# GLA's order of work and banks, the gating MLP's v two tiles ahead, six front-end tiles in flight

## What was changed

- **GLA.** q goes to bank 4, k stays in bank 1, and the gate projections take bank 1 and bank 4 behind them, with new waits on VectorE's gate products of two blocks back. VectorE makes the gates of block j - 1 between the second and third state update of block j, and the scan comes last in the block. ScalarE makes the two Exps of the decays behind the evictions of v and of the transposed k, just ahead of the first gate. POOL interleaves state copies and gate products, and issues weight DMAs behind them.
- **Gating half.** v runs two tiles ahead in three pairs of banks (`v_bank`); the spatial matmuls have banks 6 and 7. The norm's weight is loaded once as a row `gB` over 128 partitions (a DMA of 512 KB) and multiplied in VectorE's scaling of v, which now covers both halves; the bias is then added by two instructions of 128x512. ScalarE has no eviction of v any more. The matching row of `vrows` is no longer loaded.
- **Front end.** Six tiles in flight in place of four (NF), statistics five ahead in place of three (FLEAD). In the last output ScalarE also evicts two tiles ahead: tiles 0 and 1 before the loop, then m + 2 in step m.

The diff, cut to its core, in the order of the file (SyncE, POOL, TensorE, ScalarE, VectorE):

```diff
--- before.py
+++ after.py
+NF = 6
+FLEAD = 5
...
-        even_xf = [cv([D], F32) for _ in range(4)]
+        even_xf = [cv([D], F32) for _ in range(NF)]
...
     def n_front(self, F, i):
-        return 16 * (4 * F + i // 4 + 1)
+        return 16 * (F * len(range(i % NF, NT, NF)) + i // NF + 1)
...
-        for i in range(4):
+        for i in range(NF):
...
-        k = i % 4
-        if i >= 4:
-            e.wait_ge(s.p_tr, NT * F + i - 3)
+        k = i % NF
+        if i >= NF:
+            e.wait_ge(s.p_tr, NT * F + i - NF + 1)
...
-            self.sp_front(e, F, 3)
+            for i in range(3, NF):
+                self.sp_front(e, F, i)
         for m in range(NT):
             if m + 2 < NT:
                 load(m + 2)
-            if F is not None and m + 4 < NT:
-                self.sp_front(e, F, m + 4)
+            if F is not None and m + NF < NT:
+                self.sp_front(e, F, m + NF)
...
+        for j in range(-1, 16):
...
+                    if j >= 1 and i in (1, 2):
+                        y(j - 1, i - 1)
+            if j % 4 == 0 and j // 4 + 1 < 4:
+                for n in ("qk", "gv", "gg"):
+                    self.wload(e, (n, b, j // 4 + 1))
+            if j == 4:
+                self.owload(e, self.d["odd_out_w"][0:1024, :], 4 + 2 * b)
+        y(15, 0)
+        y(15, 1)
...
+            elif i >= 3:
+                e.wait_ge(s.d_vn, r - 2)
             for hf in range(2):
-                if r >= 2:
-                    e.wait_ge(s.d_vn if hf == 0 else s.a_vn, r - 1)
-                pb = banks[4 * ((i + 1) % 2) + hf]
+                pb = banks[self.v_bank(i) + hf]
...
+            e.wait_ge(s.d_vn, r + 1)
             for gq in range(2):
-                e.wait_ge(s.d_vn if gq == 0 else s.a_vn, r + 1)
-                if r >= 2:
-                    e.wait_ge(s.d_z, 2 * (r - 2) + gq + 1)
+                if r >= 1:
+                    e.wait_ge(s.d_z, 2 * (r - 1) + gq + 1)
                 for hq in range(4):
                     hh = 4 * gq + hq
-                    mm = e.matmul(banks[4 * ((i + 1) % 2) + 2 + gq][:, hq * 128:(hq + 1) * 128],
-                                  self.vn[i % 2][:, hh * 128:(hh + 1) * 128], self.wTm[:, hh, :], start=True, stop=True)
+                    mm = e.matmul(banks[6 + gq][:, hq * 128:(hq + 1) * 128], self.vn[i % 2][:, hh * 128:(hh + 1) * 128],
+                                  self.wTm[:, hh, :], start=True, stop=True)
                 mm.then_inc(s.p_z, 1)
         V1(0)
+        V1(1)
         for i in range(NT):
-            if i + 1 < NT:
-                V1(i + 1)
+            if i + 2 < NT:
+                V1(i + 2)
...
+    def v_bank(self, i):
+
+        return 2 * ((i + 2) % 3)
...
-            if rg > 0:
-                e.wait_ge(s.d_q, rg)
             if r >= 2:
-                e.wait_ge(s.d_gg, 2 * rg - 2)
+
+                e.wait_ge(s.d_gg, 2 * rg - 3)
+            elif r == 1:
+                e.wait_ge(s.d_k, rg)
             self.pe_proj(e, banks[1], w[:, :, 128:256], tg).then_inc(s.p_k, 1)
 
         def q(r):
             rg, tg = 16 * b + r, r % NG
             w = block("qk", r)
-            e.wait_ge(s.d_k, rg + 1)
-            self.pe_proj(e, banks[1], w[:, :, 0:128], tg).then_inc(s.p_q, 1)
+            if r >= 2:
+                e.wait_ge(s.d_gg, 2 * rg - 2)
+            elif r == 1:
+                e.wait_ge(s.d_q, rg)
+            elif b == 0:
+                e.wait_ge(s.a_gb, 8)
+            self.pe_proj(e, banks[4], w[:, :, 0:128], tg).then_inc(s.p_q, 1)
...
-            if v2 == 1:
-                e.wait_ge(s.d_q, jg + 2 if j < 15 else jg + 1)
-            if jg > 0:
+            if j < 15:
+
+                e.wait_ge(s.d_k if v2 == 0 else s.d_q, jg + 2)
+            else:
                 e.wait_ge(s.d_gg, 2 * jg - 1 + v2)
-            self.pe_proj(e, banks[4 if v2 == 0 else 1], w[:, :, v2 * 128:(v2 + 1) * 128], tg).then_inc(s.p_gg, 1)
+            self.pe_proj(e, banks[1 if v2 == 0 else 4], w[:, :, v2 * 128:(v2 + 1) * 128], tg).then_inc(s.p_gg, 1)
...
+                self.act_evac(e, 3, 0)
+                self.act_evac(e, 3, 1)
             for m in range(NT):
                 if b == 0:
-                    if m + 3 < NT:
-                        self.act_stats(e, 3, m + 3)
-                    self.act_evac(e, 3, m)
+                    if m + FLEAD < NT:
+                        self.act_stats(e, 3, m + FLEAD)
+                    if m + 2 < NT:
+                        self.act_evac(e, 3, m + 2)
...
-        def V1(i):
-            r = NT * b + i
-            ss = self.ss[i % 2]
+        for i in range(NT):
+            r, k = NT * b + i, i % 3
+            ss, rstd = self.vss[:, 2 * k:2 * k + 2], self.vrs[:, k:k + 1]
...
-            e.wait_ge(s.a_rs, 2 * r + 2)
-            if r >= 2:
-                e.wait_ge(s.p_z, 2 * (r - 2) + 2)
-            e.activation(self.vn[i % 2][:, 512:1024], banks[4 * ((i + 1) % 2) + 1][:, :], AF.Copy, scale=rstd[:, 0:1]
-                         ).then_inc(s.a_vn, 1)
-        V1(0)
-        for i in range(NT):
-            if i + 1 < NT:
-                V1(i + 1)
-            V2(i)
+            e.activation(rstd, rstd, AF.Exp, scale=-0.5).then_inc(s.a_rs, 1)
...
-            if j + 2 < 16:
-                rg = jg + 2
-                e.wait_ge(s.d_B, rg + 1)
-                if rg >= 2:
-                    e.wait_ge(s.d_k, rg - 1)
-                    e.wait_ge(s.d_q, rg - 1)
-                    e.wait_ge(s.q_dec, rg - 1)
-                e.activation(self.Ei[rg % 2], self.Bc, AF.Exp, scale=1.0 / 16).then_inc(s.a_Ei, 1)
-                e.activation(self.Ed[rg % 2], self.Bc, AF.Exp, scale=-1.0 / 16).then_inc(s.a_Ed, 1)
...
+        def z(i):
+            r = NT * b + i
+            for gq in range(2):
+                e.wait_ge(s.p_z, 2 * r + gq + 1)
+                e.tensor_tensor(self.yT[:, 4 * gq:4 * gq + 4, i * 128:(i + 1) * 128],
+                                banks[6 + gq][:, :].rearrange("p (a b) -> p a b", a=4),
+                                self.bB[:, gq * 512:(gq + 1) * 512].rearrange("p (a b) -> p a b", a=4), op=ALU.add
+                                ).then_inc(s.d_z, 1)
+        e.wait_ge(s.gBl, 16)
         for i in range(NT):
-            r = NT * b + i
-            ss, rstd, vn = self.ss[i % 2], self.rstd[i % 2], self.vn[i % 2]
+            r, k = NT * b + i, i % 3
+            ss, rstd, vn = self.vss[:, 2 * k:2 * k + 2], self.vrs[:, k:k + 1], self.vn[i % 2]
             e.wait_ge(s.a_sq, 2 * r + 2)
             e.tensor_tensor(ss[:, 0:1], ss[:, 0:1], ss[:, 1:2], op=ALU.add).then_inc(s.d_ss, 1)
             e.wait_ge(s.a_rs, 2 * r + 2)
             if r >= 2:
                 e.wait_ge(s.p_z, 2 * (r - 2) + 2)
-            e.tensor_scalar(vn[:, 0:512], banks[4 * ((i + 1) % 2)][:, :], rstd[:, 0:1], 1.0, op0=ALU.mult, op1=ALU.mult
-                            ).then_inc(s.d_vn, 1)
-            for gq in range(2):
-                e.wait_ge(s.p_z, 2 * r + gq + 1)
-                for hq in range(4):
-                    hh = 4 * gq + hq
-                    ins = e.scalar_tensor_tensor(
-                        self.yT[:, hh, i * 128:(i + 1) * 128],
-                        banks[4 * ((i + 1) % 2) + 2 + gq][:, hq * 128:(hq + 1) * 128], self.vcols[:, hh, 5:6],
-                        self.bB[:, hh * 128:(hh + 1) * 128], op0=ALU.mult, op1=ALU.add)
-                ins.then_inc(s.d_z, 1)
+            for hf in range(2):
+                c = slice(hf * 512, (hf + 1) * 512)
+                ins = e.scalar_tensor_tensor(vn[:, c], banks[self.v_bank(i) + hf][:, :], rstd, self.gB[:, c],
+                                             op0=ALU.mult, op1=ALU.mult)
+            ins.then_inc(s.d_vn, 1)
+            if i >= 1:
+                z(i - 1)
+        z(NT - 1)
...
+        def gates(j):
+            jg, h = 16 * b + j, j // NG
+            for v2 in range(2):
+                n = 2 * jg + v2
+                sg, tt = self.sg[v2], self.tt[v2]
+                e.wait_ge(s.a_gg, n + 1)
+                e.tensor_tensor(sg[:], banks[1 if v2 == 0 else 4][:, :], sg[:], op=ALU.mult).then_inc(s.d_gg, 1)
+                e.wait_ge(s.a_rsb, jg + 1)
+                if n >= 2:
+                    e.wait_ge(s.q_yg, n - 1)
+                e.scalar_tensor_tensor(tt[:], banks[6 + v2][:, :], self.vcols[:, 2 * h + v2, 6:7], self.rsb,
+                                       op0=ALU.mult, op1=ALU.mult).then_inc(s.d_ot, 1)
...
-            if j + 2 < 16:
-                rg = jg + 2
-                e.wait_ge(s.a_sp, rg + 1)
-                if rg > 0:
-                    e.wait_ge(s.a_Ed, rg)
-                e.tensor_tensor_scan(self.Bc, self.rmask, self.sp, 0.0, op0=ALU.mult, op1=ALU.add).then_inc(s.d_B, 1)
-            if j >= 0:
+                if j >= 1:
+                    gates(j - 1)
...
+            if j + 2 < 16:
+                rg = jg + 2
+                e.wait_ge(s.a_sp, rg + 1)
+                if rg > 0:
```

(3 more changed lines are left out.)

126 lines of the change are left out of this document (56 added, 70 removed).

## The computation

```python
def spatial_gating(u, v, norm_g, w_s, b_s):
    vh = rmsnorm(v, norm_g).reshape(B_, n, SGU_LEN, SGU_HEADS, SGU_HEAD_DIM)
    w = jnp.where(mask[None], w_s, jnp.zeros_like(w_s))
    z = jnp.einsum('hts,bnshd->bnthd', w, vh) + b_s.T[None, None, :, :, None]
    return u * z.reshape(B_, S, SGU_WIDTH)

def gla(q, k, v, log_a):
    bcum = jnp.cumsum(la, axis=2)
    q_dec = qf * jnp.exp(bcum)
    k_inv = kf * jnp.exp(-bcum)
    k_end = kf * jnp.exp(b_last[:, :, None] - bcum)
    att = jnp.where(mask, jnp.einsum('bnthk,bnshk->bnhts', q_dec, k_inv), 0.0)
    o_intra = jnp.einsum('bnhts,bnshv->bnthv', att, vf)
    def step(state, xs):
        o = jnp.einsum('bthk,bhkv->bthv', qd, state)
        state = jnp.exp(bl)[..., None] * state + jnp.einsum('bshk,bshv->bhkv', ke, vc)
```

## Baseline

| what | value |
|---|---|
| median of 3 runs | 3276.97 us (3274.13 to 3278.36) |
| the profiled execution | 3279.62 us, span of its slowest core 3277.8 us |
| cores | 3250.3 to 3277.8 us, granted clock 0.925 to 0.935 |
| TensorE busy | 2711.6 us, 83% |
| VectorE, ScalarE, POOL busy | 52%, 46%, 36% |
| DMA | 253.69 MB, 77 GB/s in the mean |
| chain that ended last | TensorE 58%, DMA 11%, VectorE 10%, ScalarE 9%, issue 9% |

### Profiler output for the unedited kernel

How to read it: one execution, slowest core, us unless ns; L and a number is a source line. 1 busy time by engine, 2 the same in 40 slices (tenths; PEclk the granted TensorE clock), 3 DMA queues, 4 the chain that set the end, 5 groups by cost and what they waited for, 6 DMA issues and landing times.

```text
span 3277.8 us, 61994 instructions; the slowest of 8 cores (3250.3 to 3277.8 us)
## 1 busy us (share of the span) xinstructions
PE 2711.6 (83%) x18256; PEld 1532.4 (47%) x18256; DVE 1710.3 (52%) x2257; ACT 1492.4 (46%) x3167; POOL 1166.5 (36%) x1010
## 2 busy tenths in 40 slices
PE   5698769798968988777889999966877788999997
PEld 3443444443354444444355665533444435566553
DVE  0356532555642263333566767755333365776777
ACT  1531231432032244444157777754444416777773
POOL 2333003224102312322146766621233215766760
PEclk9699999899999988888989999987888899999999
DMA  9844521561813272310624112054231061312105
GB/s 157 159 65 75 195 40 26 166 174 21 200 71 52 37 240 59 46 20 1 166 47 53 15 15 27 21 155 141 52 46 20 1 199 18 49 15 26 16 2 205
DMA packets 224839, 253.69 MB, mean 77 GB/s; under 512 B 91129, under 2 KB 175097, under 8 KB 224528
## 3 DMA queue, kind: packets, MB, share of 16 engines
q0 software_dynamic: 176928, 80.26, 20.0%
q1 hardware_dynamic: 47602, 169.48, 15.2%
HBM read 262.85 MB, written 67.11 MB: 101 GB/s over the span
## 4 chain that ended last, share of the span: by engine, by line
PE 58%; DMA 11%; DVE 10%; issue 9%; ACT 9%; POOL 2%; DVEq 0%; SPq 0%; ACTq 0%; POOLq 0%
PE bank L747 18%; PE bank L1111 10%; PE bank L894 5%; PE bank L1097 4%; PE bank L1128 4%; PE bank L818 4%; PE bank L1158 3%; PE bank L1143 3%; DMA arena<-x 2%; DMA wr<-ada_w 2%; PE bank L952 2%; DMA arena<-xs_scratch 2%; DVE arena L1792 2%; DMA xs_scratch<-xt 2%; PE bank L736 1%
## 5 line engine op out<-in xcount | busy, mean ns | idle before, releaser
L747 PE MATMUL bank<-hT,wr 128*128 128x512 bf16 x3072 | 756.1, 405 | 54.2 <-DVE arena L1755 43.6
L1792 DVE TENSOR_TENSOR_SCAN arena<-arena,bank 128x2048 f32<-128x2048 f32 (+15 forms) x256 | 614.4, 2412 | 264.2 <-ACT arena L1462 264.0
L747 PEld LDWEIGHTS bank<-hT,wr 128*128 128x128 bf16 x3072 | 308.8, 102 | 465.9 <-issue 157.0
L894 PE MATMUL bank<-ow,yT 128*128 128x512 bf16 x2048 | 481.0, 394 | 17.7 <-DVE tt L1676 17.4
L646 POOL TENSOR_TENSOR xt<-arena 128x1536 bf16<-128x1536 f32 (+15 forms) x171 | 341.9, 2001 | 222.6 <-PE bank L1143 116.9
L1111 PE MATMUL bank<-hT,wr 128*128 128x512 bf16 x1536 | 392.1, 381 | 30.2 <-ACT tt L1499 22.2
L1462 ACT ACTIVATE arena<-bank 128x512 f32<-128x512 f32 (+3 forms) x640 | 347.0, 544 | 104.0 <-PE bank L1128 82.1
L894 PEld LDWEIGHTS bank<-ow,yT 128*128 128x128 bf16 x2048 | 205.9, 102 | 276.2 <-issue 67.8
L1128 PE MATMUL bank<-arena 128*128 128x512 bf16 (+3 forms) x640 | 226.6, 356 | 29.1 <-ACT arena L1462 13.4
L1471 ACT ACTIVATE junk<-bank 128x512 bf16<-128x512 f32 (+3 forms) x426 | 231.0, 549 | 27.0 <-PE bank L1143 26.0
L617 POOL TENSOR_TENSOR yT<-tt,sg 128x512 bf16<-128x512 f32 x64 | 81.1, 1267 | 444.7 <-DVE tt L1772 444.7
(11 more groups left out here) (166 smaller groups left out, 4251.0 us busy)
## 6 DMA issues: line engine op xcount, KB each, us to landing
arena<-xs_scratch SPq DMA_DIRECT2D x80, 512.0 KB, 5.6
arena<-x SPq DMA_DIRECT2D x48, 512.0 KB, 7.0
xs_scratch<-xt SPq DMA_DIRECT2D x48, 512.0 KB, 5.9
xs_scratch<-arena SPq DMA_DIRECT2D x48, 512.0 KB, 5.5
xt<-xs_scratch SPq DMA_DIRECT2D x48, 512.0 KB, 5.5
wr<-even_in_w POOLq DMA_DIRECT2D x40, 512.0 KB, 7.7
wr<-odd_in_w POOLq DMA_DIRECT2D x80, 256.0 KB, 5.2
wr<-ada_w POOLq DMA_DIRECT2D x24, 512.0 KB, 17.8
```

The source lines that it names most:

```text
L747: mm = e.matmul(pb[:, :], w[:, kc, :], self.hT[:, kc, tg * 512:(tg + 1) * 512], start=(kc == 0), stop=(kc == 7))
L894: mm = e.matmul(self.banks[obanks[n % nb]][:, :], self.yT[:, j, i * 128:(i + 1) * 128], self.ow[:, j, dh * 512:(dh + 1) * 512], start=(j = ...
L1792: e.tensor_tensor_scan(row, row, bass.AP(one.tensor, one.offset, [[512, 128], [0, L]]), 1.0, op0=ALU.mult, op1=ALU.mult).then_inc(s.d_P, 1)
```

## Expected

It took loops of waits between engines to bound four stretches where TensorE idles or runs slow. Gains 170 + 76 + 14 + 46 + 5 = 311 us off 3279.6 gave 2968.6, median-adjusted to 2966; range 2925 to 3050.

## Measured

The kernel now needs 10.3% less time.

The changed kernel takes 2940.8 us against 3277.7 in the same comparison (medians of 4 runs each); the ratio is 0.8969, 95% interval [0.8953, 0.8984]. Disturbed executions are left out of every ratio; where too few others remain for one, the trace of an undisturbed core is read. The prediction was 2966, with a range of 2925 to 3050. The profiled execution's span is 2936.8 us against 3277.8, 341.0 less. The core profiled after is core 2, before it was core 7; every core's granted clock is 0.960 to 0.966 now and was 0.925 to 0.935.

What follows compares the result with a forecast made beforehand.

Steps and rivals of the forecast that it cites:

- GLA, the reordering: GLA blocks: TensorE's waits for the state update and k's eviction, with half-clock losses in k and q, go; 6.7 us together.
- GLA, the size: GLA passes: a block falls from 21.2 to 14.8 us, gaining 84.8 a pass, 170 for two.
- The 0.3 added: GLA block: 0.3 us allowed for what the count leaves out, giving 14.8 us a block.
- v part: Gating MLP's v part: TensorE bounds at 4.2 us a tile, stage 73.5 against 111.4; 76 us gained for two.
- rival 2: VectorE bounds the v part (22 us) and its products collide with scalings in the last output (14): 3002 us; 15%.
- First-layer outputs: First-layer outputs with front end: the loop keeps its length, four stalls of 7 us become three; 14 us for two stages.
- the loads run out two tiles earlier: First-layer outputs: loads end two tiles sooner, so four stalls become three, one stall being 7 us.
- rival 3: First-layer outputs: six tiles remove all eight stalls, 42 us more gained: 2924 us; 7%.
- Last output: Last output of sequence one: two tiles take 12.4 us instead of 19.2, stage 102 against 148.6; 46 us gained.
- Prologue: Start of the kernel: an ada_w load issued sooner but 1.5 MB more ahead of first weights; 5 us gained, -6 to +15.
- Rival 1: GLA: the clock stays low at 0.88, costing some 38 us a pass: 3042 us; 17%.
- Rival 4: GLA: a late second gate from ScalarE delays last updates, copies and O; at 18 us into the block, 3344 us; 2%.

Runs made afterwards that it cites:

- Experiment 12: Changed kernel with each bias sum of the v part done twice; no ratio, the v tile took 5.02 us against 3.94.
- Experiment 5: Changed kernel with six front tiles in flight but ScalarE's statistics three tiles ahead instead of five; 0.8776, 2877 us.
- Experiment 6: Changed kernel with four front tiles in flight, statistics two ahead in the first-layer outputs and three elsewhere; 0.8878, 2910 us.
- Experiment 3: Changed kernel with four front tiles in flight and statistics three ahead, last output's evictions still two tiles ahead; 0.9000, 2950 us.
- Experiment 4: Changed kernel with the last output's evictions back in their own tile's step; no ratio, first to last transposes there 124.5 us against 92.7.
- Experiment 7: Changed kernel with q's projection waiting for k's eviction, though writing the new bank; 0.9115, 2988 us, passes of 231.1 and 229.5.
- Experiment 10: Changed kernel with VectorE's scan back between the two pairs of state updates, gates behind it; 0.9177, 3008 us, passes of 250.5 and 253.8.
- experiment 8: Changed kernel with VectorE's gates back ahead of the mask and first two state updates; 0.9318, 3054 us, passes of 267.5 and 267.3.
- experiment 9: Changed kernel with both VectorE's gates ahead of the mask and q's projection waiting for k's eviction; 0.9511, 3117 us.

## Afterwards

### Why the prediction was right, and where its steps missed

- **GLA, the reordering: right.** The two waits on VectorE went. Put back one at a time, VectorE's gates cost 58 us a pass, q's wait for k 20, the scan 42, the decays' Exps 7 to 10. They overlap and so don't add up to the 99 gained, but each of these places is shown to matter, most of all VectorE's order. POOL's new order, costed at nothing, has no run of its own. That the waits of k and q in their new banks are met held too.
- **GLA, the size: 28.6 us too small.** The failing term is 14.8 us a block; it is 14.09 in the timeline and 13.9 as a mean over the pass. 14.5 was the traced block less its waits and the excess of k and q; without those the block is 0.4 shorter still. Matmul groups overlap by 0.16 (k and q each start the next group 1.73 after themselves, not 1.89), and a wait had hidden that twice, between v and U and between k and q; U and O at the half clock were a little long as well, 0.2 together. The 0.3 added "for what such a count leaves out" had no row behind it, and the wait at the block's end stayed at 0.28, not 0.4 to 0.7. 0.9 x 32 is 29 us.
- **v part: right, and 12.7 us too small.** The tile is 3.94, not 4.2, again by the overlap of ends (3.49 + 0.45 from start to start): 14 x 0.26 = 3.6 a sequence. The stage's head was taken as two v tiles, 7.2, though its window begins at the second of them: it is 4.7. The tail of 7.5 came out at 7.5 (427.90 to 435.39). Experiment 12 refutes rival 2 here: VectorE had 0.50 us to spare, because the two sums take 1.29 and not 1.5, and Ln and Exp 0.76 and not 0.9.
- **First-layer outputs: right in mechanism, 8.6 for 14.** The first did what the term said, four long gaps between stores became three, 6.7 us. The second still has four and gained 1.9: the term "the loads run out two tiles earlier" was taken as one stall in each, and did not hold there. The split is that of the two profiled cores: over the eight cores the median from first to last transposes fell by 3.4 us in the first of these outputs and by 5.3 in the second. Experiments 5 and 6 confirm why six tiles did not do what their name says (rival 3): the lead was raised by as much as the tiles.
- **Last output: right in mechanism, 42.9 for 46, and that close in part by luck.** The five loops took 71.1 us and not 62, 14.2 for two tiles and not 12.4. The four tiles behind them took 20.3 and not 24, and TensorE was 7.8 ahead and not 6, which gave most of it back (stores of the changed kernel by the timeline; TensorE's next stage starts at 2050.6):

```profile
1966.97 0.34 SPq L410 DMA_DIRECT2D out<-xt  x1
...
2038.06 0.34 SPq L410 DMA_DIRECT2D out<-arena  x1
...
2058.38 0.34 SPq L410 DMA_DIRECT2D out<-arena  x1
```

The mis-sized term of the loop is the load. The 8.1 from load to final statistics (2167.39 to 2175.49) holds these rows of the kernel before, the squares 5.04 after the issue and the eviction behind them:

```profile
2172.43 1.06 ACT L1251 ACTIVATE junk_f<-arena 128x1024 bf16<-128x1024 f32 x1 [5.92 <-DMA arena<-xs_scratch]
...
2174.11 1.51 ACT L1266 ACTIVATE hT<-bank,abT,A 128x128 bf16<-128x128 f32 x4
```

In the changed kernel the squares start 7.48 after the issue (1981.97 to 1989.45) and 6.5 to 6.9 in the other turns, while the core's DMA moves 218 GB/s in place of 163. Experiments 3 and 4 show that the evictions carry the gain. Rival 2's collision (a VectorE product slowed by a scaling beside it) did not decide: the 13 final products from 1965 to 2048 all take 1.27 to 1.29, and the scaling at 1991.64, 1.12 long, is over before the product at 1994.64. That agrees with the prediction's reason to take none of the 14 us. The rule of the Trainium skill, SBUF — State Buffer, "Who interferes with whom", tells of the two meeting, which they do not in these 13.
- **Prologue: 1.7 for 5,** within its bounds of -6 to +15. No run separates its parts.
- **Rival 1 (the clock) failed.** The pass is at 0.99. Experiments 7 and 10 show waits of 1.08 and 2.82 us a block with the clock at 0.98 to 1.00 over the passes of the profiled cores; experiment 8 one of 2.87 with 0.93 and 0.95; only with both does k run at the half clock in most blocks. The Trainium skill, TensorE: Matmul & The Clock Gate, "A second HAM failure mode", tells of a kernel in which frequent small idles between groups of matmuls make the clock swing. The trace of experiment 9 agrees, with k at 1.89 us in some blocks and 3.2 to 3.6 in most; the changed kernel's does not, where the 0.28 that remains in each block left it at 0.99.
- **Rival 4 (slower)** asked for ScalarE's second gate at 11.6 us or later in a block. VectorE's product behind it starts 2.7 us after log-decay (1289.53), without waiting.
- The sum came out at 311 for 341. GLA was 28.6 too small and the v part 12.7; of these 41 us some 18 are the overlap of groups that were counted at their whole durations (0.32 in each of 32 blocks, 0.26 in each of 28 tiles), and the allowance of 0.3 a block is 10 more. The other three terms were 12 us too large together and hid part of it.

### What to carry to other kernels

When a prefetch stalls, count from the place where a load is issued to the instruction that first needs it: buffers in flight less the consumer's lead. Deepening both by the same number leaves the loop as it was; here lowering the lead from five to three was worth 2% more on top of the change. In a pipelined loop, work out the next length from starts to starts of groups in the trace, and put the instruction that the bounding engine waits for ahead of all that only others want.

### What the runs showed of the hardware

- Waits of TensorE of nearly the same length had different effects on the granted clock: 2.82 us ahead of k in each block left it at 0.99 and 0.98 over the passes, with most blocks at 1.00 (experiment 10), 2.87 ahead of the small U matmuls and k gave 0.93 and 0.95 with some blocks at the half clock and others not (experiment 8), and adding 1.08 between k and q made k slow in most blocks (experiment 9). What tells the first two apart stays open.
- 128x512 products with one operand in PSUM took 0.68 to 0.75 us, and started 0.59 to 0.67 apart when in a row, in the v part as in GLA: a chain of them is shorter than the sum of their lengths.
